# Three split weight buffers and a lookahead of two chunks, in a kernel that streams its weights

## The diff under test

There are three pairs of `whi` and `wlo` in place of four, and both engines split two chunks beyond the block that they wait for in place of three. The cap in the first norm follows the number of pairs. The three `raw` buffers stay.

```diff
 RAW_SLOTS = 3
-SPLIT_SLOTS = 4
-AHEAD = 3
+SPLIT_SLOTS = 3
+AHEAD = 2
 CH = 2048
...
             def norm_hi(n, s):
...
                     if n == "ret" and j:
-                        split_until(min(j + 2, 4))
+                        split_until(min(j + 2, 3))
...
             def norm_lo(n, s):
...
                     if n == "ret":
-                        split_until(min(j + 2, 4))
+                        split_until(min(j + 2, 3))
```

## What the kernel has to compute

```python
proj = rmsnorm(h, g_norm) @ w_in              # retention: 1024 x 6144
proj = rmsnorm(h, g_kv) @ w_kv                # shared keys and values: 1024 x 3072
def compress_blocks(a, pe, w1, w2):           # once for keys, once for values
    ...                                       # 15 windows of 32 rows for each of 4 groups
    blocks = (blocks + pe).reshape(b, g, n_cmp, CMP_LEN * d)
    return jax.nn.gelu(blocks @ w1) @ w2      # w1: 4096 x 256
proj = rmsnorm(h, g_norm) @ w_in              # sparse attention: 1024 x 4144
h = x @ w_in[i]                               # second block: 1024 x 9216
```

## Where the time went without the edit

| quantity | value |
|---|---|
| median of three runs | 916.87 us |
| the profiled execution, its own time | 917.05 us |
| its span | 915.0 us |
| mean granted TensorE clock | 0.994 |
| TensorE matmul (PE) | 888.4 us busy, 97% |
| VectorE (DVE) | 569.2 us busy, 62% |
| ScalarE (ACT) | 482.7 us busy, 53% |
| split, high part, L773 (ACT) | 266.6 us in 145, mean 1845 ns |
| split, low part, L1168 (DVE) | 317.4 us in 145, mean 2204 ns |
| load of a `kv_w` chunk, issue to landing | 5.3 us |
| load of a `cmp_w_k` chunk, issue to landing | 7.2 us |

### One profiled run, no edit

One profiled execution on the slowest core, in us unless ns is written; L12 is line 12 of the kernel. 1 busy time (PEld: TensorE's weight loads), 2 busy tenths in 40 slices (PEclk: granted clock), 3 DMA queues, 4 the chain that ended last, 5 costly groups with the idle time before them and its releaser, 6 DMA issues.

```text
span 915.0 us, 13668 instructions
## 1 busy us (share of the span) xinstructions
PE 888.4 (97%) x5662; PEld 786.1 (86%) x5662; DVE 569.2 (62%) x831; ACT 482.7 (53%) x709; POOL 37.1 (4%) x48
## 2 busy tenths in 40 slices
PE   5999999999999999999999999899999999999995
PEld 5998898888799988878878687788998889999994
DVE  4885565546685675544646346786559548567675
ACT  5433433327655766665757436644434448756630
POOL 1000000000100000000000002100020000000002
PEclk9999999999999999999999999999999999999998
DMA  8755544543767875324142356465556526454421
GB/s 296 269 191 182 183 134 144 196 140 113 231 200 251 278 233 165 126 93 127 58 138 75 131 185 208 158 237 184 190 177 232 184 92 212 157 185 152 132 86 46
DMA packets 81325, 154.95 MB, mean 169 GB/s; under 512 B 3761, under 2 KB 11953, under 8 KB 81265
## 3 DMA queue, kind: packets, MB, share of 16 engines
q1 hardware_dynamic: 79760, 149.23, 48.9%
q0 software_dynamic: 1504, 4.85, 1.8%
HBM read 153.03 MB, written 1.05 MB: 168 GB/s over the span
## 4 chain that ended last, share of the span: by engine, by line
PE 90%; ACT 3%; DVE 3%; DMA 2%; issue 1%; POOL 0%; SPq 0%; POOLq 0%; DVEq 0%; ACTq 0%
PE acc L1742 14%; PE acc L1743 13%; PE acc L1744 13%; PE acc L1733 7%; PE acc L1734 7%; PE acc L1735 7%; PE acc L1720 5%; PE acc L1718 5%; PE acc L1719 5%; PE misc L1873 2%; DMA raw<-in_ret_w_in_dram 2%; PE misc L1761 2%; PE misc L1846 2%; ACT whi L773 2%; DVE wlo L1168 1%; PE misc L1862 1%
## 5 line engine op out<-in xcount | busy, mean ns | idle before, releaser
L1168 DVE TENSOR_TENSOR wlo<-raw,whi 128x2048 fp32r<-128x2048 f32 (+1 forms) x145 | 317.4, 2204 | 166.8 <-ACT whi L773 166.2
L773 ACT ACTIVATE whi<-raw 128x2048 fp32r<-128x2048 f32 (+1 forms) x145 | 266.6, 1845 | 162.1 <-PE acc L1735 81.1
L1742 PE MATMUL acc<-xhiA,whi 128*128 128x256 f32 x576 | 165.2, 287 | 0.5 <-DVE wlo L1168 0.5
L1743 PE MATMUL acc<-xloA,whi 128*128 128x256 f32 x576 | 163.6, 284 | 0.0
L1744 PE MATMUL acc<-xhiA,wlo 128*128 128x256 f32 x576 | 163.4, 284 | 0.0
L1742 PEld LDWEIGHTS acc<-xhiA,whi 128*128 128x128 f32 x576 | 110.9, 193 | 2.9 <-issue 2.2
L1743 PEld LDWEIGHTS acc<-xloA,whi 128*128 128x128 f32 x576 | 110.9, 193 | 0.0
L1744 PEld LDWEIGHTS acc<-xhiA,wlo 128*128 128x128 f32 x576 | 110.9, 193 | 0.0
L1742 PE MATMUL acc<-xhiC,whi 128*128 128x256 f32 x320 | 93.6, 292 | 0.3 <-DVE xloC L1192 0.3
L1744 PE MATMUL acc<-xhiC,wlo 128*128 128x256 f32 x320 | 90.7, 283 | 0.0
L1743 PE MATMUL acc<-xloC,whi 128*128 128x256 f32 x320 | 90.7, 283 | 0.0
(11 more groups left out here) (253 smaller groups left out, 1579.6 us busy)
## 6 DMA issues: line engine op xcount, KB each, us to landing
raw<-in_w_in_dram SPq DMA_DIRECT2D x36, 1024.0 KB, 5.1
raw<-in_ret_w_in_dram SPq DMA_DIRECT2D x22, 1024.0 KB, 5.2
raw<-in_nsa_w_in_dram SPq DMA_DIRECT2D x16, 1024.0 KB, 5.2
raw<-in_kv_w_dram SPq DMA_DIRECT2D x12, 1024.0 KB, 5.3
raw<-in_ret_w_out_dram SPq DMA_DIRECT2D x8, 1024.0 KB, 5.1
raw<-in_ple_w_gate_dram SPq DMA_DIRECT2D x8, 1024.0 KB, 5.2
raw<-in_nsa_w_out_dram SPq DMA_DIRECT2D x8, 1024.0 KB, 5.1
raw<-in_cmp_w_k_dram SPq DMA_DIRECT2D x4, 1024.0 KB, 7.2
```

Source lines behind the costliest of these rows:

```text
L773: nc.scalar.activation(whi[c % SPLIT_SLOTS][:, 0:size], raw[c % RAW_SLOTS][:, 0:size], ACT.Copy).then_inc(hi_done, 1)
L1168: nc.vector.tensor_tensor(wlo[c % SPLIT_SLOTS][:, 0:size], raw[c % RAW_SLOTS][:, 0:size], whi[c % SPLIT_SLOTS][:, 0:size].bitcast(F32), AL ...
L1742: nc.tensor.matmul(o, wh, xh, start=s0, stop=False, skip_group_check=True)
L1743: nc.tensor.matmul(o, wh, xl, start=False, stop=False, skip_group_check=True)
```

## Timing with the edit

Slower: a run takes 1.6% more time than it did.

The change made the kernel slower: 929.94 us (median; 929.81 to 933.99) against 916.82 us for the kernel before in the same runs, a ratio of 1.0155 with a 95% interval of 1.0127 to 1.0183. The profiled execution took 930.03 us, with a span of 927.9 us, 12.9 us more than before.

A forecast was written before the change was run, and what follows sets the result against it. The prediction took TensorE, busy 97% of the span, to bound the kernel. Some 7 us for the compression plus 1 us for norms and attention led to 925 us, between 918.5 and 931 us.

The forecast's parts named there:

- Slower, because TensorE runs out of split chunks: Whole kernel: TensorE waits for chunks not split beforehand, mainly at the compression; slower by over 0.2% given 0.82.
- The compression, forecast at 7 us: Compression chunks of `cmp_k` and `cmp_v`: late splits and about 1 us for loads at each, together some 7 us.
- the third chunk of `cmp_k` slips from 289.2 to 290.8 us: First compression run: the third chunk is split after the eviction of `ks`, a loss of 1.6 us.
- about 2.4 us each: Late splits at the compression, without loads: 2.4 us for `cmp_k`, 2.3 to 2.7 us for `cmp_v`.
- The 2 us set aside for later loads: Compression: raw buffers come free with their split, so next loads start later, about 1 us at each run.
- There the lost pair should cost next to nothing: Usual chunks: two ready give TensorE about 11 us of work against some 4 us for a split.
- 1 us for norms and attention: Norms and attention stages: VectorE splits later among its other work, adding 1 us.
- The strongest way to the other side: Norms, evictions: engines free sooner, compression's delay absorbed, about 916 us; no own chance, within 0.2% got 0.11, faster 0.07.

## Afterwards

### Why the prediction was too low

The main cause of the 13 us is the lookahead of two: with the fourth pair put back and a lookahead of two the kernel took 929.73 us, as the changed one did (929.94 us). Each chunk is split by ScalarE, which makes its high part, and then by VectorE, which subtracts to get the low part; the lookahead sets where in their programs this stands. It acts at two places. At one, the start of the second block's attention, VectorE makes a low part that TensorE needs only behind a wait of 11 us for something else; moving that one subtraction ahead of the wait took the changed kernel to 922.76 us. At the other, the two runs of compression chunks (`cmp_k` and `cmp_v`), one chunk less is split beforehand. With three split calls put back where a lookahead of three has them, and four pairs, the kernel took 917.63 us against 916.40 us for the kernel before. With the same calls and three pairs it took 922.27 us: at the compression the missing pair alone kept the loss too.

- **Slower, because TensorE runs out of split chunks: right.** It was busy for nearly the same time (888.4 us before, 891.1 after), and its wait for splits at the compression's line rose from 0.7 to 4.1 us.
- **The compression, forecast at 7 us: the mechanism was right, the terms only in part.** It cost 5.7 us in the changed kernel, 1.3 us of it by a lower clock that was not forecast. The forecast that the third chunk of `cmp_k` slips from 289.2 to 290.8 us behind the eviction came true (290.9 us). TensorE's idle time grew by 1.65 us in the first run of chunks and 1.91 us in the second, where about 2.4 us each was expected. The 2 us set aside for later loads did not show: one chunk's load came later (it was split at 296.18 us in place of 291.16 us), but TensorE was not kept waiting. Behind the second run stood 5 us at a granted clock of 0.66. With VectorE's one subtraction moved, the kernel had the same idle time here and no lower clock, and the compression cost 4.4 us. So the sum came nearer to 7 us than its own terms did, by luck.
- **"There the lost pair should cost next to nothing", with 1 us for norms and attention: this step failed.** This was said of all stages other than the compression. The argument set 11 us of split work against the 4 us that a split takes, as if the two engines were free to split as soon as a pair is. But a split happens where the program has it. VectorE's last split ahead of the second block's attention is at its wait for the block `kh1`; a lookahead of three includes the first chunk of `zb0`, the block that TensorE takes next but one, and a lookahead of two ends a chunk short. The next call stands behind the wait for the exponential that gives the factor lambda, which ends at 758.7 us, some 12 us after the chunk's high part was done (746.6 us). That cost TensorE 4.76 us of idle time and about 2.4 us at half clock: between 671 and 873 us the changed kernel fell back by 7.4 us, where 1 us was forecast. Doing only this to the kernel before, with its four pairs and lookahead of three, made it 923.47 us (917.00 before on the same chip), so that the price is 6.5 us by itself. VectorE's own waits in the kernel before had it in sight: it already stood 11.27 us at this line, with the chunk for TensorE split before it and not behind.
- **The strongest way to the other side, engines free sooner for norms and evictions: it did not come.** TensorE's wait for normed rows was 12.7 us before and 12.6 us after, and its waits for the low parts of such rows (L1227) grew from 2.5 to 3.7 us, about the 1 us set aside. The changed kernel was 5.7 us late at 351 us and 5.5 us late at 666 us, but that shows no gain in the norms: from 584 to 587.5 us the kernel before ran at a granted clock of 0.51, and the changed one at 1.00 at the same work (589 to 593 us).
- **The number of pairs** matters in two ways that the runs showed apart. It limits the lookahead: three pairs with a lookahead of three took 977.73 us. There an eviction comes behind a split that cannot start before the last matmul of the block to be evicted; ahead of one norm this put some 4 us of splitting before the addition that the norm waits for. And it limits the mend: the same three split calls put back with three pairs in place of four left 922.27 us, with a wait of 3.4 us at the compression's line (0.7 us with four).

The Trainium skill ("TensorE: Matmul & The Clock Gate", section "Architectural detail: the array is 16× 32×32, not 1× 128×128") calls the queues of ScalarE and VectorE strict first in, first out. The trace agrees: VectorE was idle for 11.25 us with a subtraction behind the wait whose inputs were ready all that time (the high part since 746.6 us).

### What to carry to other kernels

When engines run in program order, the slack of a prefetch is not the number of buffers times the work in one: for each consumer, find the last call that fills its buffer and the longest wait between that call and the next. Read the waits of the filling engine, not only of the engine that is fed; one that stands for 11 us without hurting anyone is the place where one step less of lookahead will. Where, as here, the fill call stands ahead of the eviction, change lookahead and buffers together, with at least one buffer more than the lookahead (three of each took 977.73 us). Put the fill calls ahead of long waits before paying for more buffers: one line gave back 7 of the 13 us here.

### What was not expected of the hardware

A TensorE gap cost more than its length. Behind the 4.76 us without a matmul at 756 us the granted clock was 0.50, the lower level of 1.2 GHz, until about 766 us, and matmuls of 256 columns started 0.21 us apart in place of 0.12 us. The Trainium skill ("TensorE: Matmul & The Clock Gate", section "Wait — 56ns, not 53.3ns?") gives one start per N ÷ 1.2 GHz at the lower level, 213 ns for 256 columns by that rule (an estimate from the page); the trace agrees with its 0.21 us. At the higher level the page's rule would give about 109 ns (an estimate from the page too); the trace shows 120 ns here, each matmul with its own weight load, and the measurement decides.

A shorter gap did not always bring this. From 320 to 325 us TensorE was busy for about 2.4 of 5 us in the changed kernel and also in the one with VectorE's low part moved forward; over the next 5 us the granted clock was 0.66 in the profiled execution of the first and 1.00 in that of the second. In the kernel before it was 1.00 there, and it fell at 584 us, where the changed kernel kept 1.00. What decides between the two stays open.
